# Loads and sums of the last token tiles of two mixture-of-experts layers reordered, and the filter tables requested behind the first weights

### What is the reference?

```python
def reference(x, c, ctx, c_ctx, w_ada, b_ada, norm_mix, norm_ffn, ab_w_in, ...):
    for i in range(DEPTH):                       # DEPTH = 2
        with_ctx = i < DEPTH - 1
        mod_x = jax.nn.silu(c) @ w_ada[i] + b_ada[i]
        mod_c = jax.nn.silu(c_ctx) @ w_ada[i] + b_ada[i]
        ...
        if i % 2 == 0:
            yc, yx = mixer_ab(hc, hx, ...)       # uses hyena_filters(L, w1, b1, f1, w2, b2, f2, w3)
        else:
            yc, yx = mixer_da(hc, hx, ...)
        x = x + sx[2] * yx
        hx = rmsnorm(x, norm_ffn[i]) * (1.0 + sx[4]) + sx[3]
        if with_ctx:
            ...
            y_all = moe(h_all, *moe_w)
            ctx = ctx + sc[5] * y_all[:B * Lc].reshape(B, Lc, D)
            x = x + sx[5] * y_all[B * Lc:].reshape(B, L, D)
        else:
            x = x + sx[5] * moe(hx.reshape(B * L, D), *moe_w).reshape(B, L, D)
    return rmsnorm(x, norm_final)

def moe(h, w_r, b_r, wg, wu, wd, swg, swu, swd):
    eidx, w = route(h, w_r, b_r)
    return swiglu(h, swg, swu, swd) + routed_experts(h, eidx, w, wg, wu, wd)
```

### What does the change do?

- The filter tables that TensorE's third filter layer and VectorE read (taps_loads: 512, 512 and 768 KB and a small row) are requested by GpSimd when the first modulation weights have landed, not at once.
- The store of the fourth last unit is issued ahead of the down weights requested in the same step. In layer 0 the third and the fourth late load are issued ahead of the store of the last unit but one; the fourth goes to a slot of spent gate and up weights in place of a down slot, and so waits for an earlier event.
- TensorE adds the rows of the first two of the last three units before it waits for the last unit's rows to be copied out. Of loaded rows it now adds one per token in layer 0 (before two) and the two of the third load of layer 1's second tile (before none).
- VectorE copies the last unit's half before it adds loaded rows. Of the second late tile in layer 1 GpSimd now makes three additions in place of five, and VectorE adds the last load's two rows behind those of TensorE. The final scaling of each tile follows its own norm.
- In layer 0 SyncE's dense loads for layer 1 wait for VectorE's last addition of loaded rows, not for the landing of the loads.

Left out of the diff is a path for experts with more tokens than their unit holds, which these inputs do not take.

```diff
@@ -72,6 +72,7 @@
 UNITS_BEFORE = (0, len(UNITS[0]))
 LATE = 3
 LATE_TILES = (1, 2)
+TURNED = {(0, 0): 1, (1, 1): 2}
 STORES = (len(UNITS[0]), len(UNITS[1]) - LATE)
 SPENT = [(UNIT_OF[l][NE - 4] + 1, UNIT_OF[l][NE - 3] + 1) for l in range(DEPTH)]
 
@@ -507,7 +508,8 @@
         spent_w = [WS[:, u, :].rearrange("p (a k d) -> p a k d", a=2, k=2) for u in (1, 2)]
         spent_d = [DN[:, u, :].rearrange("p (k d) -> p k d", k=2) for u in (1, 2)]
         turned = sorted((len(UNITS[0]) - k) % XG for k in (1, 3))
-        late_rows = [[[bc[:, 0, 0:2, :], bc[:, 1, 0:2, :], xg[:, turned[0]:turned[1] + 1:turned[1] - turned[0], :], spent_d[0]]],
+        late_rows = [[[bc[:, 0, 0:2, :], bc[:, 1, 0:2, :], xg[:, turned[0]:turned[1] + 1:turned[1] - turned[0], :],
+                       spent_w[0][:, 0]]],
                      [[bc[:, 0, 0:2, :], bc[:, 1, 0:2, :], spent_w[0][:, 0], spent_w[0][:, 1]],
                       [spent_w[1][:, 0], spent_w[1][:, 1], spent_d[0], spent_d[1]]]]
 
@@ -730,7 +732,7 @@
         result_out = sem("result_out")
         combine_in = [sem(f"combine_in_{i}") for i in range(3)]
         combine_used = sem("combine_used")
-        late_in = [[sem(f"late_in_{i}_{half}") for half in range(2)] for i in range(2)]
+        late_in = [[sem(f"late_in_{i}_{part}") for part in range(2 + i)] for i in range(2)]
         late_ready, late_full = sem("late_ready"), sem("late_full")
         zero_tile, zeroed = sem("zero_tile"), sem("zeroed")
         late_sum = sem("late_sum")
@@ -811,7 +813,7 @@
             def experts_over(l):
                 sp.wait_ge(E["gu_full", l], len(UNITS[l]))
                 if l == 0:
-                    sp.wait_ge(late_in[0][1], 32)
+                    sp.wait_ge(late_sum, 1)
                 with overflow(sp, l):
                     sp.wait_ge(M["pe", l], NE * 5 * LT[l][1] + 1)
 
@@ -1220,18 +1222,23 @@
 
                 return (0, 1, 2 + len(UNITS[l]) % 2, 7)[2 * i + half]
 
-            def late_products(l, i):
+            def late_products(l, i, which):
 
                 n = len(UNITS[l])
-                loaded = late_rows[l][i][2] if l == 0 else None
+                for j in which:
+                    for half in range(2):
+                        mm = nc.tensor.matmul(ps[:, late_bank(l, i, half), :], late_hot[l][:, j, i * P:(i + 1) * P],
+                                              yb[:, (n - LATE + j) % YB, half * 512:(half + 1) * 512],
+                                              start=(j == 0), stop=(j == LATE - 1 and (l, i) not in TURNED))
+                return mm
+
+            def loaded_products(l, i):
+
                 for half in range(2):
-                    cols = slice(half * 512, (half + 1) * 512)
-                    pairs = [(late_hot[l][:, j, i * P:(i + 1) * P], yb[:, (n - LATE + j) % YB, cols]) for j in range(LATE)]
-                    if l == 0:
-                        pairs += [(ident, loaded[:, k, cols]) for k in range(2)]
-                    for j, (left, right) in enumerate(pairs):
-                        mm = nc.tensor.matmul(ps[:, late_bank(l, i, half), :], left, right,
-                                              start=(j == 0), stop=(j == len(pairs) - 1))
+                    for k in range(TURNED[l, i]):
+                        mm = nc.tensor.matmul(ps[:, late_bank(l, i, half), :], ident,
+                                              late_rows[l][i][2][:, k, half * 512:(half + 1) * 512],
+                                              start=False, stop=(k == TURNED[l, i] - 1))
                 return mm
 
             def experts(l):
@@ -1294,14 +1301,20 @@
                 for v in range(len(units)):
                     step(v)
                 down_of(len(units) - 1)
+                pe.wait_ge(late_ready, l + 1)
+                pe.wait_ge(slot_table, UNITS_BEFORE[l] + len(units))
+                late_products(l, 0, range(LATE - 1))
                 pe.wait_ge(E["y_read_a", l], len(units))
                 pe.wait_ge(E["y_read_d", l], len(units))
-                pe.wait_ge(late_ready, l + 1)
-                pe.wait_ge(slot_table, UNITS_BEFORE[l] + len(units))
+                mm = late_products(l, 0, [LATE - 1])
                 if l == 0:
                     pe.wait_ge(late_in[0][1], 32)
-                for t in range(LATE_TILES[l]):
-                    late_products(l, t).then_inc(late_full, 1)
+                    mm = loaded_products(0, 0)
+                mm.then_inc(late_full, 1)
+                if l:
+                    late_products(1, 1, range(LATE))
+                    pe.wait_ge(late_in[1][1], 16)
+                    loaded_products(1, 1).then_inc(late_full, 1)
 
             def overflow_pe(l):
                 t0, tiles = LT[l]
...
@@ -2028,14 +2043,11 @@
             def pairs_of(v):
                 return v.rearrange("p (q c) -> p q c", c=2)
 
-            def add_rows(l, i, which, done):
+            def add_rows(l, i, which):
 
                 total = late_rows[l][i][0][:, 0, :]
-                for g in which:
-                    v = late_rows[l][i][g]
-                    for k in range(2):
-                        if g or k:
-                            done(V.tensor_tensor(total, total, v[:, k, :], ALU.add))
+                for g, k in which:
+                    link(V.tensor_tensor(total, total, late_rows[l][i][g][:, k, :], ALU.add))
 
             def overflow_dve(l):
                 t0, tiles = LT[l]
...
@@ -2257,23 +2265,23 @@
                     step(v)
                     if v == len(units) - 2:
                         late_hots()
-                if l:
-                    dve.wait_ge(late_in[0][0], 64)
-                    add_rows(l, 0, (0, 1), link)
                 rows_out_half(len(units) - 1)
                 overflow_dve(l)
                 for i in range(LATE_TILES[l]):
-                    if l == 0:
-                        dve.wait_ge(late_in[0][0], 32)
-                        add_rows(0, 0, (0, 1), link)
-                        dve.wait_ge(late_in[0][1], 32)
-                        add_rows(0, 0, (3,), link)
-                    elif i == 0:
-                        dve.wait_ge(late_in[0][1], 64)
-                        add_rows(1, 0, (2, 3), link)
+                    if i == 0:
+                        dve.wait_ge(late_in[0][0], (32, 64)[l])
+                        add_rows(l, 0, ((0, 1), (1, 0), (1, 1)))
+                        dve.wait_ge(late_in[0][1], (32, 64)[l])
+                        if l == 0:
+                            add_rows(0, 0, ((2, 1), (3, 0)))
+                            first_row = late_rows[0][0][0][:, 0, :]
+                            V.tensor_tensor(first_row, first_row, late_rows[0][0][3][:, 1, :], ALU.add)\
+                                .then_inc(late_sum, 1)
+                            dve.wait_ge(late_sum, 1)
+                        else:
+                            add_rows(1, 0, ((2, 0), (2, 1), (3, 0), (3, 1)))
                     else:
-                        dve.wait_ge(late_sum, 5)
-                        add_rows(1, 1, (3,), link)
+                        dve.wait_ge(late_sum, 4)
                     total = late_rows[l][i][0][:, 0, :]
                     dve.wait_ge(late_full, l + i + 1)
                     for half in range(2):
@@ -2281,11 +2289,18 @@
                         bank_at = (0, 1, 2 + len(units) % 2, 7)[2 * i + half]
                         ins = V.tensor_tensor(total[:, cols], total[:, cols], ps[:, bank_at, :], ALU.add)
                     link(ins)
+                    if i:
+                        dve.wait_ge(late_in[1][2], 16)
+                        add_rows(1, 1, ((3, 0), (3, 1)))
                     t = t0 + i
                     link(V.tensor_tensor(total, total, bc[:, t // 2, 2, :], ALU.mult))
                     V.tensor_tensor(X[:, t, :], X[:, t, :], total, ALU.add).then_inc(residual, 1)
                     if l:
                         norm_inverse("final", i)
+                        if i == 0:
+                            dve.wait_ge(final_in, 16)
+                        V.scalar_tensor_tensor(out=hrow_da[:, i, :], in0=X[:, t, :], scalar=rstd[:, t:t + 1],
+                                               in1=final_g, op0=ALU.mult, op1=ALU.mult).then_inc(result, 1)
 
             def combine(l, k):
 
@@ -2395,11 +2410,6 @@
             diagonals("1bg")
             experts_phase(1)
 
-            dve.wait_ge(final_in, 16)
-            for j in range(2):
-                V.scalar_tensor_tensor(out=hrow_da[:, j, :], in0=X[:, 2 + j, :], scalar=rstd[:, 2 + j:3 + j],
-                                       in1=final_g, op0=ALU.mult, op1=ALU.mult).then_inc(result, 1)
-
 
         @block.gpsimd
         def _(pool):
...
@@ -2504,7 +2522,7 @@
 
                 def late_load(i, g):
                     pool.dma_start(late_rows[l][i][g], by_token[t0 + i, :, 2 * g:2 * g + 2, :])\
-                        .then_inc(late_in[i][g // 2], 16)
```

(44 more changed lines are left out.)

### What did one profiled run look like?

The page is one execution under the profiler, slowest core; times in us unless marked ns, Lnnn a source line. Parts: engine busy times, 40 slices in busy tenths (PEclk is TensorE's granted clock), DMA queues, the critical chain, the costliest instruction groups (busy, mean ns, idle before and its releaser), DMA issues.

```text
span 2286.6 us, 20144 instructions
## 1 busy us (share of the span) xinstructions
PE 2033.0 (89%) x7273; PEld 947.9 (41%) x7273; DVE 656.2 (29%) x1736; ACT 421.2 (18%) x875; POOL 592.7 (26%) x606
## 2 busy tenths in 40 slices
PE   5999999989889999999998788976879999878884
PEld 2663544444444444444443243433434444333331
DVE  4224220253372122221221253145441111111114
ACT  2210011330101121121121111143111122111111
POOL 2000000000003454554444100000024555455542
PEclk9999999999989999999999899988889999999997
DMA  9325322260427999999999755161448999999995
GB/s 321 145 70 193 113 73 74 74 220 10 169 88 262 363 420 418 411 405 396 391 389 395 294 189 230 55 214 69 163 190 320 396 396 406 371 419 410 408 384 208
DMA packets 136918, 601.41 MB, mean 263 GB/s; under 512 B 22990, under 2 KB 23801, under 8 KB 83760
## 3 DMA queue, kind: packets, MB, share of 16 engines
q0 software_dynamic: 86464, 478.13, 52.4%
q1 hardware_dynamic: 46992, 118.57, 14.1%
q10 hardware_dynamic: 3360, 3.37, 0.5%
HBM read 579.36 MB, written 61.34 MB: 280 GB/s over the span
## 4 chain that ended last, share of the span: by engine, by line
PE 71%; DMA 17%; DVE 7%; ACT 2%; issue 2%; POOL 1%; POOLq 0%; DVEq 0%; SPq 0%; ACTq 0%
PE ps L842 49%; DMA arena<-in_exp_w_up,arena 13%; PE ps L1125 10%; PE ps L1142 4%; PE ps L1245 3%; PE ps L869 3%; PE ps L849 2%; DMA arena<-y_rows 2%; DMA arena<-in_w_ada 1%; DMA arena<-in_da_w_in 1%; DVE arena L2366 1%; PE ps L1233 0%; POOL arena L2565 0%; ACT arena L1449 0%; ACT arena L1390 0%
## 5 line engine op out<-in xcount | busy, mean ns | idle before, releaser
L842 PE MATMUL ps<-arena 128*128 128x512 f32 (+4 forms) x3186 | 1304.9, 570 | 55.6 <-DMA arena<-in_hy_freq 13.6
L842 PEld LDWEIGHTS ps<-arena 128*128 128x128 f32 (+1 forms) x3186 | 606.5, 206 | 645.9 <-issue 577.2
L1125 PE MATMUL ps<-arena 128*64 128x512 f32 x1280 | 307.9, 637 | 69.7 <-DMA arena<-in_exp_w_up,arena 69.7
L2232 DVE SCALAR_TENSOR_TENSOR arena<-ps,arena 128x256 f32<-128x256 f32 x88 | 59.1, 671 | 628.0 <-ACT arena L1617 628.0
L2412 POOL DMA_INDIRECT arena<-in_exp_w_gate,arena x122 | 123.3, 1011 | 397.4 <-PE ps L1125 208.4
L2460 POOL DMA_DIRECT2D h_rows<-arena x6 | 3.2, 538 | 801.3 <-DVE arena L1772 801.3
L1125 PEld LDWEIGHTS ps<-arena 128*64 128x64 f32 x1280 | 104.2, 146 | 246.6 <-issue 246.6
L1449 ACT ACTIVATE arena<-ps 128x512 f32<-128x512 f32 (+3 forms) x185 | 98.7, 546 | 443.0 <-PE ps L842 262.9
L1617 ACT ACTIVATE arena<-ps 128x256 f32<-128x256 f32 x88 | 34.0, 387 | 659.2 <-PE ps L1125 352.9
L849 PE MATMUL ps<-arena 128*128 128x128 f32 x531 | 95.5, 296 | 63.8 <-DVE arena L2355 19.8
L2225 DVE COPY arena<-ps 128x512 f32<-128x512 f32 x88 | 60.9, 692 | 302.9 <-PE ps L842 167.3
(11 more groups left out here) (231 smaller groups left out, 943.1 us busy)
## 6 DMA issues: line engine op xcount, KB each, us to landing
arena<-in_w_ada SPq DMA_DIRECT2D x24, 2048.0 KB, 9.1
arena<-y_rows POOLq DMA_DIRECT2D x24, 1024.0 KB, 9.2
arena<-in_ab_w_in SPq DMA_DIRECT2D x9, 2048.0 KB, 9.2
y_rows<-arena POOLq DMA_DIRECT2D x3, 4096.0 KB, 20.3
arena<-in_da_w_in SPq DMA_DIRECT2D x6, 2048.0 KB, 20.8
arena<-in_ab_w_out SPq DMA_DIRECT2D x3, 2048.0 KB, 7.9
arena<-in_exp_w_gate SPq DMA_DIRECT2D x6, 1024.0 KB, 19.8
arena<-in_exp_w_up SPq DMA_DIRECT2D x6, 1024.0 KB, 21.8
```

Source lines behind the costliest of these rows:

```text
L842: mm = nc.tensor.matmul(dst, l, r, start=(i == 0), stop=(i == last))
L1125: mm = nc.tensor.matmul(dst[j * HALF_SLOTS:(j + 1) * HALF_SLOTS, :], x[:, c * P + j * HALF_SLOTS:c * P + (j + 1) * HALF_SLOTS], w[j][:, :, ...
L2232: V.scalar_tensor_tensor(out=act_chunks(act[:, i, :]), in0=pairs_of(ps[:, 2 + i, ED:2 * ED]), scalar=slot_w[:, v:v + 1], in1=pairs_of(gsil ...
```

### What were the times without the change?

| | |
|---|---|
| time, median of 3 runs | 2288.55 us (2286.88 to 2291.18) |
| the profiled execution: its own time, its span | 2288.94 us, 2286.6 us |
| busy shares of the span | PE 89%, PEld 41%, DVE 29%, ACT 18%, POOL 26% |
| chain that ended last, by engine | PE 71%, DMA 17%, DVE 7%, ACT 2%, issue 2%, POOL 1% |
| DMA waits on that chain | expert weights 13%, y_rows 2%, in_w_ada 1%, in_da_w_in 1% |
| GB/s in the first of 40 slices (57 us each) | 321 |
| GB/s in the last eight slices | 396 406 371 419 410 408 384 208 |

### What was expected?

The prediction took three stretches, the start and the ends of layers 0 and 1, to lie on the path that sets the end, so gains add: 4.3 + 8.5 + 10 = 22.8 us off, giving 2266 us, range 2259 to 2274.

### Did it help?

The kernel needs nearly the same time, 0.36% less.

Over ten runs of each, the changed kernel took 2282.07 us (median, 2278.22 to 2290.88) and the kernel before 2291.42 us (2286.88 to 2295.25): a ratio (of the means) of 0.9964 with a 95% interval of 0.9954 to 0.9973, or 8.2 us of 2291.42. It is faster, but by about a third of the 22.8 us that were forecast, and outside the range. The profiled execution took 2281.61 us, its span 2279.8 us. The busy shares are nearly the same.

What follows compares the result with a forecast made beforehand.

Steps and rivals of the forecast that it cites:

- the middle step: Layer 0's end: VectorE reaches its sum 10 to 11 us sooner, layer 1's first weights give part back; 8.5 us.
- The start: Kernel start: first modulation weights land sooner because 1.8 MB of filter tables are loaded behind them; 4.3 us off.
- The prediction's way to a slower kernel: Both layers: earlier row loads delay last down weights and layer 1's first weights over 25 us; about 2294 us, slower 0.04.
- The end of layer 1: Layer 1's end: GpSimd's five additions, 11.5 us, leave the path and VectorE becomes the limit; 10 us off.

### Why the prediction of 2266 us was wrong

The kernel gained 8.2 us where 22.8 were forecast. Direction and mechanism were right at both ends; the middle step failed, and it holds nearly all of the difference. It took for granted that layer 1's first weights would give back only 2 us of what was won before them. In fact all of what was won before them, and some 3 us more, went into waits of 6.8 and 6.5 us for these weights and matmuls at a lower clock behind them, mainly because VectorE, done sooner, set off row loads for a later tile that took DMA time from them: with these loads held back the kernel was 8 us faster.

**The start: right within its error.** Forecast were 4.3 us, because 1.8 MB of tables no longer share the DMA engines with the first weights. With the tables asked for at once and all else as changed, the ratio to the kernel before was 0.9985 in place of 0.9964, which makes the part worth 4.8 us by the times, though only roughly (0.9975 to 0.9995 against 0.9954 to 0.9973); by the traces it is 2.7 us at 51.6 us and 1.7 us at the end of layer 0's experts. The first weights land 6.1 us sooner than in that kernel (15.9 for 22.0 us). TensorE gives more than half back at once: 1.7 us waiting for the third weights and 1.0 us for the normalised rows, and its first 16 matmuls take 0.6 us longer. To read the gain off the traces of before and after would have been a mistake: they differ by 5.8 us there, of which 3.1 us also lie between two kernels with the same start. Of that lead 2.3 us were gone by 516 us, in stretches whose code is the same in both kernels.

**The end of layer 0: the step that failed.** The prediction said that VectorE would reach the sum 10 to 11 us sooner, and that layer 1's first weights would give only 2 us back, 8.5 us gained. VectorE did reach it 10.1 us sooner, counted from the start of the last unit's down products (13.2 for 23.3 us; by the clock of the traces 1293.6 for 1305.5 us). All of it was lost: with layer 0's end as before and all else as changed the kernel was faster, 0.9941 of the kernel before in place of 0.9964. The part costs about 5 us by the times (with intervals that just touch) and about 3 by the traces.

The main cause is a load that nobody had changed. Three buffers carry the row loads of the tiles summed next, and each use by VectorE lets GpSimd ask for another 1 MB. VectorE, free sooner, released these buffers sooner, and GpSimd asked for the next four loads from 1306 us on in place of 1318 us. Three of these four belong to a tile whose sum starts only at 1344.9 us. They went into DMA engines that were already full at about 400 GB/s with layer 1's first weights, so the second weights landed at 1325.3 us, 30.0 us after they were asked for in place of 21.5, and TensorE waited 6.8 and 6.5 us for weights where it had not waited before. With only these later loads held back until the second weights were there, the weights landed 6.2 us sooner measured from the last unit's down products, the third projection (the third run of 16 matmuls with layer 1's weights) started 8.3 us sooner, and the kernel took 2272.31 us, 0.9929 of the kernel before (0.9913 to 0.9945): 8 us faster than the changed kernel. That takes away the loss, but it does not bring the 8.5 us that the step had claimed: against the kernel with layer 0's end as before it is 2.7 us by the times, within the noise, and 5.6 us by the traces. The rest is the wait for the first weights. They landed 15 us after they were asked for, about as in the kernel before (14.3 us), and were asked for no sooner, so TensorE, ready sooner, waited 7.0 us for them even with the later loads held back. The prediction had 2 us for this.

Two other causes were tried. With the fourth row load of the tile summed first back in its old slot, layer 1's weights could be asked for when that load had landed and no longer behind VectorE's last addition. They came 3.9 us sooner and the third projection 4.9 us sooner (0.9941 of the kernel before, 0.9927 to 0.9956, which overlaps the changed kernel's interval). So the new slot of that load costs something, because it lies in a slot of the coming weights, while the DMA engines moved only 47 GB/s from 1290 to 1295 us. That is a second, smaller cause. With all the row loads held back, those of the very next tile too, the first weights landed 8.0 us after they were asked for in place of 15.0, the second 17.7 us sooner measured from the last unit's down products, and the kernel gained nothing by the times (0.9959 for 0.9964): TensorE then waited 11.6 us for a copy that VectorE makes only behind that tile's sum.

The waits cost clock as well. The 16 matmuls behind each wait for weights took 8.9 and 9.7 us where 16 such matmuls take 7.0 us in a run without a pause. The granted clock reads 0.50, the lower level of 1.2 GHz, from 1300 to 1310 us, where TensorE was busy for 2.1 us of 10, 0.66 in the 5 us behind the first wait and 0.50 in the 5 us behind the second, and 1.00, the level of 2.4 GHz, from 1315 to 1320 us.

The prediction's way to a slower kernel was that row loads asked for earlier would hold up the last down weights and layer 1's first weights by more than 25 us (on its own sum that gives 2291 us, not the 2294 us it names). It named the right weights, but as a risk outside the sum. The expert weights were not held up: TensorE's last two waits for them in layer 0 come to 9.9 us for 9.5 before, and all of layer 1's to 52.0 us for 53.0.

The Trainium skill, page "DMA: Bandwidth & Descriptors", section "Queues, rings and completion order", says that each DMA engine takes turns between the queues that have work for it, a packet at a time. By that rule a later transfer on a second queue need not wait for the first queue's. The trace agrees: SyncE's second weights landed 30.0 us after the request with GpSimd's three row loads, asked for 14 to 22 us behind the weights, and 22.7 us without them.

**The end of layer 1: right in kind, 2.6 us too large.** Forecast were 10 us, because GpSimd's five additions, 11.5 us, leave the path and VectorE becomes the limit. They left it, and VectorE was. The stretch from the last down products to the end shrank from 45.8 to 38.4 us, by 7.4. The prediction took VectorE's additions at 1.25 us each without asking what GpSimd does meanwhile: two of them ran beside GpSimd's and took 3.07 and 3.25 us, 3.9 us more than by their undisturbed duration. With GpSimd's three additions cut to one column, which leaves most loaded rows of that tile out of the sum, both took 1.22 us and the stretch 34.2 us, 4.2 us less. With that price in the sum the step would have come out at 6 us, so the measured 7.4 us hold 1.3 us that the sum did not have either; no run shows where they come from.

**The sum, put right.** By the times, 4.8 us gained at the start and 5.3 us lost at layer 0's end, and by the traces 7.4 us gained at layer 1's end make 6.9 us, against 8.2 us measured (interval 6.2 to 10.5 us). That the three agree so well with it is partly luck, as the first two are known only to a few us. The forecast of the middle alone was wrong by 11 to 14 us.

### What carries over to other kernels?

When an engine that frees buffers is made faster, list what its faster releases trigger, and when: here the faster sums called up 3 MB of rows for a later tile into full DMA engines, ahead of weights that TensorE was about to wait for. Ask too whether what the next engine waits for will come sooner: here the first weights did not, and 7 us of the gain ended in that wait. In a stretch where the DMA engines are full, ask which transfer the next step needs and hold the others behind it; an early request is only free where there is room. And price an addition by what its neighbour engine does at that moment, not by its duration elsewhere.

### What did the runs show of the hardware that was not expected?

VectorE and GpSimd additions with both inputs in SBUF did not run side by side but took turns. In the last stretch GpSimd's first addition ran from 2256.43 to 2258.76 us; VectorE's, begun at 2256.77, ended at 2259.84, which is 1.08 us behind it; GpSimd's second ended at 2262.05, and VectorE's second at 2263.13, again 1.08 us behind. VectorE's took 3.07 and 3.25 us for 1.22 alone, GpSimd's second and third 3.32 and 3.21 us for 2.33.

The Trainium skill, page "SBUF — State Buffer", section "Who interferes with whom", calls the port pair that the two engines share an exclusive lock, and says that a VectorE instruction with two inputs in SBUF contends with a GpSimd instruction that reads SBUF. The trace agrees.

The runs of identical code also differed by clock: the same 296 matmuls in layer 0 took 121.34 us in some kernels' traces and 122.73 or 124.28 us in others, although no edit touches them, and the granted clock from 320 to 445 us read 1.00, 0.99 and 0.97 there. A microsecond or two at one place of two traces proves nothing here; lengths from a nearby common point, and ratios over several runs, do.
